# Splitting half of the gated heads and the first output weights inside the prompt attention

**Profiler page.** How to read it: one execution, slowest core, us unless ns; L and a number is a source line. 1 busy time by engine, 2 the same in 40 slices (tenths; PEclk the granted TensorE clock), 3 DMA queues, 4 the chain that set the end, 5 groups by cost and what they waited for, 6 DMA issues and landing times.

```text
span 2276.0 us, 47774 instructions
## 1 busy us (share of the span) xinstructions
PE 2146.5 (94%) x17752; PEld 1901.5 (84%) x17752; DVE 824.0 (36%) x1227; ACT 738.9 (32%) x1208; POOL 402.8 (18%) x570
## 2 busy tenths in 40 slices
PE   3799999999999998999999999989998889998999
PEld 2688888898889987999999999877777755557999
DVE  4523132232343325323232333433323346665221
ACT  3322212222132223222222334544444445554221
POOL 2110000101000001344234553012221110000000
PEclk7799999999999997999999999999999999999999
DMA  7575766657634453464543336778787631113442
GB/s 236 172 222 153 225 194 183 206 169 223 198 99 140 139 172 97 149 194 134 189 114 105 98 99 202 223 239 259 251 282 254 201 105 47 48 29 102 131 139 79
DMA packets 374985, 370.00 MB, mean 163 GB/s; under 512 B 17793, under 2 KB 289354, under 8 KB 374034
## 3 DMA queue, kind: packets, MB, share of 16 engines
q1 hardware_dynamic: 338562, 287.25, 42.2%
q0 software_dynamic: 20640, 63.51, 8.5%
q10 hardware_dynamic: 15616, 16.98, 2.1%
HBM read 335.67 MB, written 49.21 MB: 169 GB/s over the span
## 4 chain that ended last, share of the span: by engine, by line
PE 85%; DVE 5%; issue 4%; DMA 3%; ACT 2%; SPq 1%; POOLq 0%; POOL 0%; ACTq 0%; DVEq 0%
PE main L363 57%; PE main L904 7%; PE acc L794 3%; PE aux L1112 3%; PE main L1155 2%; PE aux L985 2%; PE acc L1180 2%; PE acc L1047 1%; PE aux L998 1%; DMA v_ring<-cache_sel_kv 1%; PE aux L844 1%; DVE act_lo L656 1%; DVE a_max L1964 1%; PE acc L1029 1%; PE main L1164 1%
## 5 line engine op out<-in xcount | busy, mean ns | idle before, releaser
L363 PE MATMUL main<-act_hi,w_hi 128*128 128x260 f32 x3616 | 1048.7, 290 | 45.6 <-DVE act_lo L656 16.8
L363 PE MATMUL main<-act_lo,w_hi 128*128 128x260 f32 x3616 | 1029.2, 285 | 0.0
L363 PE MATMUL main<-act_hi,w_lo 128*128 128x260 f32 x3616 | 1028.6, 284 | 0.0
L363 PEld LDWEIGHTS main<-act_hi,w_hi 128*128 128x128 f32 x3616 | 688.6, 190 | 114.7 <-issue 79.1
L363 PEld LDWEIGHTS main<-act_lo,w_hi 128*128 128x128 f32 x3616 | 689.9, 191 | 0.1
L363 PEld LDWEIGHTS main<-act_hi,w_lo 128*128 128x128 f32 x3616 | 689.7, 191 | 0.0
L350 DVE TENSOR_TENSOR w_lo<-w_raw,w_hi 128x2048 fp32r<-128x2048 f32 x129 | 298.0, 2310 | 323.8 <-ACT w_hi L345 317.5
L345 ACT CAST w_hi<-w_raw 128x2048 fp32r<-128x2048 f32 x129 | 245.8, 1905 | 60.7 <-issue 24.8
L904 PE MATMUL main<-act_hi,w_hi 128*128 128x260 f32 x512 | 166.5, 325 | 0.0
L1442 ACT COPY sel_k_t<-aux 128x512 f32<-128x512 f32 x160 | 92.2, 584 | 176.3 <-PE aux L985 172.2
L904 PE MATMUL main<-act_hi,w_lo 128*128 128x260 f32 x512 | 148.6, 290 | 0.0
(11 more groups left out here) (276 smaller groups left out, 2053.2 us busy)
## 6 DMA issues: line engine op xcount, KB each, us to landing
cmp_pages<-cache_cmp_kv SPq DMA_DIRECT2D x256, 256.0 KB, 3.7
w_raw<-w_in_odd SPq DMA_DIRECT2D x56, 1024.0 KB, 5.7
w_raw<-w_in_even SPq DMA_DIRECT2D x40, 1024.0 KB, 5.7
k_ring<-cache_sel_kv SPq DMA_DIRECT2D x128, 256.0 KB, 4.0
v_ring<-cache_sel_kv POOLq DMA_DIRECT2D x128, 256.0 KB, 4.3
w_raw<-w_out_even SPq DMA_DIRECT2D x16, 1024.0 KB, 6.8
w_raw<-w_out_odd SPq DMA_DIRECT2D x16, 1024.0 KB, 7.0
win_kv_sample_out<-state_win_kv SPq DMA_DIRECT2D x8, 2044.0 KB, 10.3
```

What stands on the lines that cost most here:

```text
L363: ins = nc.tensor.matmul(MP[:, b, 0:HALF], w_[:, slot, k, :], x_[:, k, b * HALF:(b + 1) * HALF], start=(k == 0 and q == 0), stop=(k == KT ...
```

**Starting point.**

- time, median of 3: 2271.11 us (2269.78 to 2278.66)
- time of the profiled execution: 2277.57 us
- span of the profile: 2276.0 us
- mean granted TensorE clock: 0.966
- busy TensorE products / weight loads: 2146.5 us (94%) / 1901.5 us (84%)
- busy VectorE / ScalarE / GpSimd: 824.0 (36%) / 738.9 (32%) / 402.8 us (18%)
- prompt attention, four passes: about 1840 to 2068.4 us, 56.5 us each
- last projection, 16 tiles: 2074.6 to the end

**Reference program.**

```python
def odd_output(x, o, z, w_out):
    b, t = x.shape[:2]
    gated = o.reshape(b, t, C_WIDTH).astype(x.dtype) * jax.nn.silu(z)
    return x + (gated @ w_out).astype(x.dtype)
...
# odd layer, prompt
q, kvc, kvs, kvw, gates, z = odd_project(xp, pos_p, *ow)
xp = odd_output(xp, nsa_prompt(q, gates, kvc, kvs, kvw), z, w_out_odd[li])
```

**Patch.** The memory is laid out anew: the values, probabilities and transposed probabilities of the attention move to the upper halves of `HH` and `HL`, so that the lower eight slices of each are free; the copy of the compressed scores moves behind the buffers of the last projection; the gates move to the first slot of `WL`, which leaves the second slot of `WH` and `WL` free. A buffer `w_raw_early` (`WRX`) takes the first weight tile of the last projection when the sample attention is over. In the third pass (`i == 2`) ScalarE and VectorE split heads 0 to 7, one each in every third unit; in the fourth (`i == 3`) they split the early weight tile in four pieces each. After the attention only heads 8 to 15 are split. The first tile of the projection (`main_joined`) takes slices 0 to 7 for both halves first, then 8 to 15 for both, and each bank waits for its own last gated head. The transfers of the first two residuals and of the second weight tile are issued in another order.

```diff
@@ build, the layout @@
-        o = H_OFF
+        EARLY = KT // 2
+        o = H_OFF + EARLY * T * 4
         VB, o = at("v_static", o, [P, 2, 2, TT, P])
         PR, o = at("probs", o, [P, 4, SEQ])
-        PT_, o = at("probs_t", o, [P, 2, TT, SEQ])
-        CS, o = at("cmp_s_t", o, [P, SEQ])
+        assert o <= H_OFF + KT * T * 4
+        PT_, o = at("probs_t", H_OFF + (KT + EARLY) * T * 4, [P, 2, TT, SEQ])
+        assert o <= WHL_OFF
+        WRX, _ = at("w_raw_early", L1_OFF, [P, KT, P])
+        CS, o = at("cmp_s_t", ODD_END, [P, SEQ])
...
-        SZH, o = at("sz_head", o, [P, 2, T])
-        assert o <= WHL_OFF + 32768
+        assert o <= WHL_OFF + 8192
+        SZH, o = at("sz_head", WHL_OFF + 16384, [P, 2, T])
+        assert o <= WHL_OFF + 24576
@@ SyncE @@
             sp.wait_ge(sem("z_out"), 16 * HEADS + 16)
+            sp.wait_ge(sem("pv_done"), NS)
+            nc.sync.dma_start(WRX[:], w_oout[:, :, 0:P]).then_inc(w_landed[N_ODD_OUT % 2], 16)
...
             sp.wait_ge(sem("s4_done"), 32 * KV)
             sp.wait_ge(sem("x1_out"), 256)
-            with sp.Fori(0, 8) as i:
+            def load_res(n, slot, kt):
+
+                wait(sp, evac[1], n)
+                nc.sync.dma_start(XO[:, slot], x1_scr[bass.ds(kt, 1)].rearrange("a p t -> p (a t)")).then_inc(
+                    sem(f"res_landed{slot}"), 16)
+
+            n, half = tile_no(N_ODD_OUT, 2, 0, 1)
+            load_w(sp, n, half, w_oout[:, :, P:2 * P])
+            sp.wait_ge(w_split, N_ODD_OUT + 3)
+            load_res(n - 1, 1 - half[1], 0)
+            load_res(n, half[1], 1)
+            with sp.Fori(1, 8) as i:
...
@@ TensorE @@
-            pe.wait_ge(sem("o_used"), HEADS + 2)
             pe.wait_ge(sem("c4_probs_t"), KV)
+
+            def main_joined(n, half):
+
+                slot = half[1]
+                pe.wait_ge(w_split, n + 3)
+                for late in range(2):
+                    for b in range(2):
+                        pe.wait_ge(sem("o_used"), HEADS + 1 + b)
+                        pe.wait_ge(evac[b], n + 1)
+                        for k in range(EARLY * late, EARLY * (late + 1)):
+                            if b == 0:
+                                pe.wait_ge(sem("lo_done"), KT * 3 + k + 1)
+                            for q, (w_, x_) in enumerate(((WH, HH), (WH, HL), (WL, HH))):
+                                ins = nc.tensor.matmul(MP[:, b, 0:HALF], w_[:, slot, k, :],
+                                                       x_[:, k, b * HALF:(b + 1) * HALF],
+                                                       start=(k == 0 and q == 0), stop=(k == KT - 1 and q == 2))
+                            if k == KT - 1:
+                                ins.then_inc(mm_done, 1)
@@ ScalarE, in the loop over the units @@
+                    if i == 2 and w % 3 == 2 and w // 3 in range(1, EARLY + 1):
+                        k = w // 3 - 1
+                        act.wait_ge(sem("o_used"), k + 3)
+                        nc.scalar.copy(HH[:, k], A[:, k, :]).then_inc(sem("hi_done"), 1)
+                    if i == 3 and w in (5, 9, 13, 17):
+                        ks = slice(w - 5, w - 1)
+                        if w == 5:
+                            act.wait_ge(w_landed[N_ODD_OUT % 2], 16 * (N_ODD_OUT // 2) + 16)
+                        ins = nc.scalar.copy(WH[:, N_ODD_OUT % 2, ks], WRX[:, ks])
+                        if w == 17:
+                            ins.then_inc(w_hi, 1)
...
-            act.wait_ge(sem("o_used"), HEADS + 2)
+            act.wait_ge(sem("o_done"), HEADS + 1)
+            for k in range(EARLY, KT):
+                act.wait_ge(sem("o_used"), k + 3)
+                nc.scalar.copy(HH[:, k], A[:, k, :]).then_inc(sem("hi_done"), 1)
             for b in range(2):
                 act.sem_inc(sem(f"y_out{b}"), 32)
-            split_hi(act, N_ODD_OUT, (N_ODD_OUT // 2, N_ODD_OUT % 2))
-            split_act_act(act, 3)
@@ VectorE, in the loop over the units @@
+                    if i == 2 and w % 3 == 0 and w // 3 in range(3, EARLY + 3):
+                        split_act_one(dve, 3, w // 3 - 3)
+                    if i == 3 and w in (19, 21, 23, 25):
+                        ks = slice(2 * (w - 19), 2 * (w - 19) + 4)
+                        dve.wait_ge(w_hi, N_ODD_OUT + 1)
+                        slot = N_ODD_OUT % 2
+                        ins = nc.vector.tensor_tensor(WL[:, slot, ks], WRX[:, ks], WH[:, slot, ks].bitcast(F32),
+                                                      ALU.subtract)
+                        if w == 25:
+                            ins.then_inc(w_split, 1)
...
             dve.sem_inc(held, 1)
-            split_lo(dve, N_ODD_OUT, (N_ODD_OUT // 2, N_ODD_OUT % 2))
-            split_act_dve(dve, 3)
+            for k in range(EARLY, KT):
+                split_act_one(dve, 3, k)
```

More of the change, by code:

```diff
@@ L256, in build @@
         YS, o = at("y_rows", o, [P, 2, 5, P])
+        ODD_END = o
         assert o <= SKT_OFF
@@ L277, in build @@
         QC, _ = at("q_cmp", SKT_OFF, [P, REP, SEQ])
-        o = H_OFF
+        EARLY = KT // 2
+        o = H_OFF + EARLY * T * 4
         VB, o = at("v_static", o, [P, 2, 2, TT, P])
         PR, o = at("probs", o, [P, 4, SEQ])
-        PT_, o = at("probs_t", o, [P, 2, TT, SEQ])
-        CS, o = at("cmp_s_t", o, [P, SEQ])
+        assert o <= H_OFF + KT * T * 4
[3 more added lines that the diff above has]
+        CS, o = at("cmp_s_t", ODD_END, [P, SEQ])
+        assert o <= SKT_OFF
         o = WHL_OFF
@@ L603, in _ @@
             sp.wait_ge(sem("x1_out"), 256)
-            with sp.Fori(0, 8) as i:
+            def load_res(n, slot, kt):
[8 more added lines that the diff above has]
+            with sp.Fori(1, 8) as i:
                 for c in range(2):
                     n, half = tile_no(N_ODD_OUT, 2, i, c)
-                    slot = half[1]
                     col = nc.sync.snap((2 * i + c) * P, min_val=0, max_val=D - P)
@@ L610, in _ @@
                     load_w(sp, n, half, w_oout[:, :, bass.ds(col, P)])
-                    wait(sp, evac[1], n)
-                    nc.sync.dma_start(XO[:, slot], x1_scr[bass.ds(kt, 1)].rearrange("a p t -> p (a t)")).then_inc(
-                        sem(f"res_landed{slot}"), 16)
+                    load_res(n, half[1], kt)
             for b in range(2):
@@ L682, in split_act_act, with split_act_one @@
                 nc.scalar.copy(HH[:, k], A[:, k, :]).then_inc(sem("hi_done"), 1)
+        def split_act_one(dve, q, k):
+            dve.wait_ge(sem("hi_done"), KT * q + k + 1)
+            nc.vector.tensor_tensor(HL[:, k], A[:, k, :], HH[:, k].bitcast(F32),
+                                    ALU.subtract).then_inc(sem("lo_done"), 1)
         def split_act_dve(dve, q):
             for k in range(KT):
-                dve.wait_ge(sem("hi_done"), KT * q + k + 1)
-                nc.vector.tensor_tensor(HL[:, k], A[:, k, :], HH[:, k].bitcast(F32),
-                                        ALU.subtract).then_inc(sem("lo_done"), 1)
+                split_act_one(dve, q, k)
         @block.tensor
@@ L1214, in out_pass @@
                     n, half = tile_no(N_ODD_OUT, 2, i, c)
-                    main(pe, n, half, None, 3 if first and c == 0 else None)
-                    if not (first and c == 0):
+                    if first and c == 0:
+                        main_joined(n, half)
+                    else:
+                        main(pe, n, half)
                         pn, (_, ps_) = tile_no(N_ODD_OUT - 1, 2, i, c)
```

**Outcome.** New time over old: 0.9934, so faster.

| | before | after |
|---|---|---|
| first comparison, median (5 runs each) | 2276.55 us (2269.78 to 2278.66) | 2260.25 us (2256.43 to 2263.65) |
| ratio after / before, 95% interval | | 0.9934 (0.9915 to 0.9954) |
| profiled execution, time / span | 2277.57 / 2276.0 us | 2256.43 / 2254.8 us |
| mean granted TensorE clock of it | 0.966 | 0.974 |
| busy TensorE / VectorE / ScalarE | 2146.5 / 824.0 / 738.9 us | 2130.4 / 823.3 / 738.4 us |

The kernel became faster by 0.66% in this comparison.

The account below looks back on a forecast made before the run. The prediction took TensorE to bound the kernel on both sides of the joint. Gaining 9.8 us there (6.1 + 3.7) less 3 us for inserted subtractions gave 6.8 us net, so 2264.3 us, range 2257 to 2271.

Parts of the forecast that it names:

- the joint: Between last attention product and last projection: removing the pause and slow restart was to gain 6.1 + 3.7 = 9.8 us.
- 6.1 of pause: Before the first projection product: TensorE's wait for gating and splitting, 6.14 us, was to go.
- 3.7 of slow restart: First 45 projection products: 9.07 us where 5.4 would do, from half clock and VectorE's head splitting; 3.7 us to go.
- Its first 48 products: Start of the projection: 48 products, 5.7 us, were to cover VectorE's splitting of eight heads, about 5.6 us.
- Each inserted subtraction: VectorE inside the attention: twelve subtractions of 0.57 to 0.69 us, mostly hidden, were to cost 0.25 us each, 3 us in all.
- The copies on ScalarE: Twelve copies inside the attention were to cost nothing, since ScalarE works ahead of what is needed.
- the case that was given 8 in 100: Whole kernel: faster by over 0.5%, chance 0.08.
- The fear that the inserted work would cost its full time: Inside the attention: nothing hidden, subtractions at 0.65 and copies at 0.5 us add 13.8 us against 9.8 gained, giving 2275 us.

Follow-up runs that it names:

- the second, with more runs: Changed kernel, unchanged, run later on another chip, 12 runs beside 17 of the kernel before: 2266.31 us against 2274.62, ratio 0.9967 (0.9953 to 0.9980).
- Seven traces: Sample attention in two traces each of the kernel before and the changed kernel, and one each with pause put back, only weights early, only heads early: 404.2 to 417.9 us.

**Why the prediction was right in mechanism and size, and where it was not.**

The main cause of the measured outcome is the joint between the prompt attention and the last projection. Before, TensorE stood still for 6.14 us from the last attention product to the first projection product, came back at half clock (25 products in 5.5 us) and was then held to VectorE's pace of splitting heads. After, the projection starts in the same hundredth of a microsecond in which the attention ends, its clock stays at 1.00, and 46 products fit into 5.5 us. From the last attention product to the end of the second tile the time fell from 33.01 to 23.14 us, by 9.87 us. When the pause alone was put back, with layout and early splits kept, the kernel was as slow as before: ratio 0.9995 (0.9982 to 1.0008).

- The joint was to give 9.8 us, 6.1 of pause and 3.7 of slow restart. Right: 9.87 us by the traces. The two parts were told apart by the kernel that had the pause alone: 5.91 us of standing still and a first tile of 13.83 instead of 11.67 us, 2.2 us of slow clock. What is left of the 3.7, some 1.5 us, goes by difference to the pace of the head splitting, which that kernel didn't have.
- Its first 48 products, 5.7 us, were to cover the splitting of the other eight heads. Right, and with time to spare. VectorE split them from 2057.93 to 2062.89, one in 0.62 us. The products that need the first of them came up at about 2062.8 (48 products at 0.12 us behind 2057.08), those that need the last at about 2065.3 (21 products further), 2.4 us after it was ready; TensorE showed no wait. With all sixteen heads split late, a pause of 1.7 us and VectorE's pace cost 3.4 us. What the new order of the first tile adds was not tried by itself: by an estimate from these starts, the old order would have wanted the last head at about 2062.5, some 0.4 us before it was ready.
- Each inserted subtraction was to cost 0.25 us, 3 us in all. This is the term that was mis-sized: the twelve cost 1.0 us. The eight head splits lengthen the third attention pass from 56.55 to 57.52 us; with them taken out it is 56.55 again. The four weight pieces cost 0.03 us. Nor was the cost an even share of each. Six of the eight head subtractions delayed TensorE by nothing; all of the 0.97 us came from two, 0.60 us from the first, which fell where TensorE was already waiting for VectorE (that wait grew from 0.57 to 1.17 us), and 0.37 us from the last, at the end of the pass, where VectorE had no maximum left to wait for. So what decided was the place and not the length. The copies on ScalarE, taken as free, were taken out only together with the subtractions; no such copy stands in the chain that ended last in the third pass, which agrees with their being free. So the change is worth 9.87 - 1.0 = 8.9 us by the traces, 0.39%, where 6.8 us were forecast.
- The time was put at 2264.3 us, and within 0.5% at 88 in 100. The first comparison said 0.66% faster (0.9934, 0.9915 to 0.9954) at 2260.25 us, the second, with more runs, 0.33% (0.9967, 0.9953 to 0.9980) at 2266.31 us. The traces' 0.39% lies inside the second interval and just outside the first, and the time forecast lies between the two medians. The first comparison by itself is the case that was given 8 in 100, faster by over 0.5%. That its time still fell into the range of 2257 to 2271 us was in part luck: the forecast took its 6.8 us from 2271.11 us, a median of three runs, where five gave 2276.55 and later ones 2275.49 and 2274.62 us. From 2276.55 the same forecast would have been 2269.8 us, with a range from about 2262, above the 2260.25 us measured. What the forecast left out is a spread that has nothing to do with the change. Between the first profiled pair 13.7 of the 21.2 us stand in the sample attention, where all engines run the same instructions. Seven traces of that stretch took 404 to 418 us, 411, 413 and 418 of them with the new layout too, and its length follows the time at half clock (13.7 to 44.5 us). The five runs of the changed kernel in the first comparison had a mean granted clock of 0.9734 and a mean time of 2259.7 us, its twelve later ones 0.9701 and 2267.2 us. Whether the first five were lucky by chance or by their chip was not tried.

The Trainium skill, in "TensorE: Matmul & The Clock Gate", section "What's actually happening", says that one and the same kernel has a different number of slow products at its start from run to run. The seven traces show such a difference in the middle of a kernel, 13.7 to 44.5 us at half clock for the same instructions.

The fear that the inserted work would cost its full time, 13.8 us, and turn the gain around did not come true: only 1.0 us of it showed. (The twelve copies took 0.62 to 0.63 us each, where the sum behind the fear had 0.5, and the subtractions 0.68 to 0.69 us.)

**What to carry to other kernels.**

Where TensorE stands still between two stages while other engines prepare operands, count the restart too: of the 9.9 us that this joint cost only 6.1 were the pause, the rest was half clock and the pace of the engine that prepared the operands. Here half of the preparation done early was enough, since the first tile's own products covered the other half. Work put on an engine that waits for the one that sets the pace can cost nothing, if it falls where that engine would wait: of 8 subtractions of 0.69 us six cost nothing, and the two that fell where VectorE had no such wait cost 0.60 and 0.37 us. Moving those two to other rounds was not tried. When a trace differs in a stretch whose instructions are the same, compare the granted clock there and take more traces before giving the difference to the change.

**What the runs showed of the hardware.**

- At the joint, longer pauses were followed by more slow time. After a pause of 6.14 us TensorE ran at 0.51 for 5.5 us (1.2 GHz in nearly the whole of it), after 5.91 us at 0.60 for 6 us, after 4.3 us at 0.73 for 5.3 us, and after 1.7 us at 1.00.
- Pauses of the same length can be followed by very different amounts of slow time. In the sample attention a pause of 3.03 us was followed by 4 us at 0.50, and in another execution the same pause, 3.04 us, by 4 us at 1.00.
- A kernel can spread by 27 us on one core (2260.07 to 2286.69 us in 47 runs of the kernel before on one chip; 2268.47 to 2284.24 us in 17 on another), and the spread follows the mean granted clock: in 35 of the 47 runs, 1.7 us less for each 0.001 of clock, with a correlation of -0.84.
